# Reordering the first block of an eight-core two-layer streaming encoder: the gate projection moves ahead of attention

### What is the reference?

```python
def rec_attn_mixer(x, ...):                      # layer 0, the block that the change touches
    z = x @ w_in                                 # 2048 x 2880
    u, gate, c_q, c_kv, k_pe = split(z)          # 1024, 1024, 512, 256, 64 columns
    u_c, new_conv = causal_conv(u, conv_buf, conv_w, conv_b)           # width 4
    r, ig = sigmoid(u_c @ ga_w + ga_b), sigmoid(u_c @ gx_w + gx_b)     # 8 blocks of 128
    a = exp(-8 * r * softplus(-lam));  b = sqrt(1 - a * a) * (ig * u_c)
    h = scan(h[t] = a[t] * h[t-1] + b[t])
    rec_out = h * gelu(gate)
    q = (rms_norm(c_q, q_norm_g) @ w_uq);  q_pe, k_pe through rope
    attn_out = mla_attention(q_nope, q_pe, ckv, kpe, pos, w_uk, w_uv)  # 8 heads, chunk-causal mask
    return concat([rec_out, attn_out]) @ w_out   # 2048 x 2048

# trunk, per layer l:  mixer, then layer_norm(alpha * x + .)
#   layer 0: rec_attn_mixer, layer 1: pool_mixer
#   both: cross-attention into 256 memory tokens, then relu(x @ up)**2 @ down with hidden 8192,
#   each followed by a layer norm of alpha * x + result.  Shapes: 256 prompt rows, 32 sample rows, float32.
```

### What was edited?

The chunk order of the first block is written out as a list. The gate projection's 8 chunks come one by one between the window products of u, ahead of attention's end, and both gate tiles are transposed before the recurrence's gates; all 16 gate products of the recurrence run among attention's transposes and means. Ratio, root, scan and the product with the gate run in two halves of four channel tiles. The output projection takes the chunks of the attention rows of its first two tiles ahead of the wait for the recurrence. The softplus table moves behind the sixth convolution, and the gates' weights are loaded in two pieces. The four cut-out blocks of PE's program became functions of the same content.

```diff
+FIRST = (("ckv", 0), ("ckv", 1), ("cq", 0), ("cq", 1), ("kpe", 0), ("cq", 2), ("cq", 3), ("u", 0), ("gate", 0), ("gate", 1),
+         ("u", 1), ("gate", 2), ("gate", 3), ("u", 2), ("uq", 0), ("uq", 1), ("uq", 2), ("u", 3), ("gate", 4), ("uk", 0),
+         ("u", 4), ("gate", 5), ("u", 5), ("gate", 6), ("u", 6), ("gate", 7), ("uv", 0), ("u", 7))
+WOUT = ((0, 0), (0, 1), (1, 0), (1, 1), (0, 2), (0, 3), (1, 2), (1, 3)) + tuple((i, j) for i in (2, 3) for j in range(4))
...
-    GT = at("GT", [P, LT, OWN], "BIG", 33280)
+    GT = [at("GT0", [P, 4, OWN], "BIG", 50496), at("GT1", [P, 4, OWN], "XS", 0)]
...
+        def run_chunk(name, i, j):
+
+            t = tile[name, i]
+            c, per = tile_chunk(t, j), PLAN.tiles[t][2]
+            out = ps[0:PAIR, acc_bank(t), :]
+            if j == 0 and t >= 2:
+                pe.wait_ge(evacuated, t - 1)
+            for kk in range(4):
+                half = kk // 2
+                if kk % 2 == 0:
+                    pe.wait_ge(chunk_split, 2 * SPLIT_NUMBER[c] + half + 1)
+                x = stationary(name, i, j, kk)
+                high = WHIGH[:, high_slot(c, half), 512 * (kk % 2):512 * (kk % 2) + 512]
+                low = WLOW[:, raw_slot(c), 512 * kk:512 * kk + 512]
+                MM(out, x, high, start=(j == 0 and kk == 0), stop=False)
+                last = MM(out, x, low, start=False, stop=(j == per - 1 and kk == 3))
+                if kk % 2:
+                    last.then_inc(chunk_used, 1)
...
+        window_product("ckv", 0)
+        window_product("ckv", 1)
+        pe.wait_ge(sem("own_low"), 1)
+        run_chunk("cq", 0, 0)
+        run_chunk("cq", 0, 1)
         window_product("kpe", 0)
-        pe.wait_ge(sem("own_low"), 1)
+        run_chunk("cq", 0, 2)
+        run_chunk("cq", 0, 3)
         pe.wait_ge(sem("tables_in"), 16)
-        run_tile("cq", 0, latent_sums)
+        latent_sums()
         window_product("u", 0)
         fold_tile("cq", 0)
+        run_chunk("gate", 0, 0)
+        run_chunk("gate", 0, 1)
         window_product("u", 1)
-
-        pe.wait_ge(sem("kpe_done"), 1)
-        pe.wait_ge(sem("ckv_done"), 1)
-        pe.wait_ge(sem("past_in"), 32)
...
+        latent_rows()
+        cq_transposed()
+        run_chunk("gate", 0, 2)
+        run_chunk("gate", 0, 3)
         window_product("u", 2)
+        transpose_tile("gate", 0)
         pe.wait_ge(post_used, post["cqT", 0] + 1)
         run_tile("uq", 0)
         run_tile("uq", 1, lambda: transpose_tile("uq", 0))
         run_tile("uq", 2, lambda: transpose_tile("uq", 1))
         window_product("u", 3)
         fold_tile("uq", 2)
+        run_chunk("gate", 1, 0)
         window_product("u", 4)
-        p = post["qpe", 0]
-        free_post(p)
-        pe.wait_ge(sem("q_roped"), 1)
...
+        roped_transposed()
+        latent_queries()
+        run_chunk("gate", 1, 1)
         window_product("u", 5)
         pe.wait_ge(post_used, post["qlat", 1] + 1)
         pe.wait_ge(sem("ckn_out"), 2)
         mla_scores(0)
         mla_scores(1)
+        run_chunk("gate", 1, 2)
         window_product("u", 6)
         mla_scores(2)
         mla_scores(3)
+        run_chunk("gate", 1, 3)
         window_product("u", 7)
+        transpose_tile("gate", 1)
+        pe.wait_ge(sem("gate_w_in"), 16)
         for j in range(4):
+            gate_product(2 * j)
+            gate_product(2 * j + 1)
             mla_transposed(j)
-        pe.wait_ge(sem("gate_w_in"), 16)
-        for g in range(LT):
+        gate_product(LT)
+        gate_product(LT + 1)
+        mla_means(0)
+        for g in range(LT + 2, LT + 6):
             gate_product(g)
+        mla_means(1)
+        gate_product(LT + 6)
+        gate_product(LT + 7)
+        mla_means(2)
+        mla_means(3)
+        attention_out()
+        for i in range(2):
+            pe.wait_ge(post_used, post["attn", 1] + 1)
+            run_chunk("wout", i, 0)
+            run_chunk("wout", i, 1)
+        pe.wait_ge(sem("rec_low"), 1)
+        for i in range(2):
+            run_chunk("wout", i, 2)
+            run_chunk("wout", i, 3)
         for j in range(4):
-            mla_means(j)
...
-        for g in range(LT, 2 * LT):
-            gate_product(g)
-        run_tile("gate", 0)
-        run_tile("gate", 1, lambda: transpose_tile("gate", 0))
-        transpose_tile("gate", 1)
-        layer("wout", 4, fold_tile, needs=("attn", 1), extra=lambda: pe.wait_ge(sem("rec_low"), 1))
+            run_chunk("wout", 2, j)
+            if j < 2:
+                fold_tile("wout", j)
+        run_tile("wout", 3, lambda: fold_tile("wout", 2))
+        fold_tile("wout", 3)
         normed("ln00")
...
-        for g in range(LT):
+        evacuate("gate", 1)
+        window_out("u", 7)
+        for g in range(2 * LT):
             gate(g)
         act.wait_ge(sem("gates"), LT)
         act.wait_ge(sem("softplus"), 1)
...
-        ahead(chunk["gate", 2], 0)
         for i in range(2):
             high(post["attn", i])
-        for g in range(LT, 2 * LT):
-            gate(g)
-        act.wait_ge(sem("ratio"), 1)
-        A(RATIO[:, :, :], RATIO[:, :, :], ACT.Sqrt).then_inc(sem("ratio_root"), 1)
-        evacuate("gate", 0)
-        evacuate("gate", 1, 3)
+        for r in range(2):
+            act.wait_ge(sem("ratio"), r + 1)
+            A(RATIO[:, 4 * r:4 * r + 4, :], RATIO[:, 4 * r:4 * r + 4, :], ACT.Sqrt).then_inc(sem("ratio_root"), 1)
+        act.wait_ge(post_used, post["gate", 1] + 1)
         for i in range(2):
-            act.wait_ge(post_used, post["gate", i] + 1)
-            A(GT[:, 4 * i:4 * i + 4, :], GT[:, 4 * i:4 * i + 4, :], ACT.Gelu_apprx_tanh).then_inc(sem("gelu"), 1)
-        act.wait_ge(sem("rec"), 1)
+            A(GT[i][:, :, :], GT[i][:, :, :], ACT.Gelu_apprx_tanh).then_inc(sem("gelu"), 1)
+        ahead(chunk["wout", 1], NEXT)
+        act.wait_ge(sem("rec"), 2)
...
+        upto("wout", 1)
         convolution(7)
-        mla_transposed(2)
-        mla_transposed(3)
+        gate_rows(1)
         for j in range(4):
-            if j != 1:
-                upto("gate", max(j - 1, 0))
+            mla_transposed(j)
+        for j in range(4):
             dve.wait_ge(sem("mla_lat"), j + 1)
             V.tensor_copy(OLT[:, j, :, :], ps[:, 6 + j % 2, 0:2 * PAIR].rearrange("p (k n) -> p k n", k=2)
                           ).then_inc(sem("mla_lat_out"), 1)
 
...
+        quarter = lambda r: slice(4 * r, 4 * r + 4)
         dve.wait_ge(sem("gates"), 2 * LT)
         chain(V.tensor_tensor(GATED[:, :, :], GATED[:, :, :], UC[:, :, :], ALU.mult))
-        dve.wait_ge(sem("ratio_root"), 1)
-        chain(V.tensor_tensor(GATED[:, :, :], GATED[:, :, :], RATIO[:, :, :], ALU.mult))
-        start = GATED[:, :, H0_AT:H0_AT + 1]
-        chain(V.scalar_tensor_tensor(out=start, in0=start, scalar=prm(C_KEEP), in1=PRM[:, C_H0:C_H0 + LT].unsqueeze(2),
-                                     op0=ALU.mult, op1=ALU.add))
-        upto("gate", 4)
-        first = 0
+        for r in range(2):
+            m4 = quarter(r)
+            dve.wait_ge(sem("decay"), 4 * r + 4)
+            chain(V.tensor_tensor(DECAY_SQ[:, m4, :], DECAY[:, m4, :], DECAY[:, m4, :], ALU.mult))
+            V.scalar_tensor_tensor(out=RATIO[:, m4, :], in0=DECAY_SQ[:, m4, :], scalar=1.0, in1=RATIO[:, m4, :], op0=ALU.add,
+                                   op1=ALU.mult).then_inc(sem("ratio"), 1)
+            low(post["attn", r])
+        first, seen = 0, 0
         for columns, n in zip(RESET_COLUMNS, (6, 2)):
             part = DECAY[:, :, columns]
-            chain(V.tensor_tensor(part, part, RESET[:, first:first + n].unsqueeze(1).broadcast_to([P, LT, n]), ALU.mult))
+            seen = step(V.tensor_tensor(part, part, RESET[:, first:first + n].unsqueeze(1).broadcast_to([P, LT, n]), ALU.mult))
             first += n
-        for m in range(LT):
-            last = V.tensor_tensor_scan(UC[:, m, :], DECAY[:, m, :], GATED[:, m, :], 0.0, ALU.mult, ALU.add)
-        last.then_inc(sem("scanned"), 1)
-        dve.wait_ge(sem("scanned"), 1)
-        upto("gate", 5)
-
-        def gate_rows(i):
-            p = post["gate", i]
-            dve.wait_ge(post_ready, p + 1)
-            V.tensor_copy(GT[:, 4 * i:4 * i + 4, :], post_view(p)).then_inc(post_used, 1)
-
+        dve.wait_ge(sem("dve_step"), seen)
         dve.wait_ge(sem("last_u"), 1)
-        gate_rows(0)
-        upto("gate", 7)
-        upto("wout", 0)
-        gate_rows(1)
-        upto("wout", 1)
+        for r in range(2):
+            m4 = quarter(r)
+            dve.wait_ge(sem("ratio_root"), r + 1)
+            chain(V.tensor_tensor(GATED[:, m4, :], GATED[:, m4, :], RATIO[:, m4, :], ALU.mult))
+            start = GATED[:, m4, H0_AT:H0_AT + 1]
+            chain(V.scalar_tensor_tensor(out=start, in0=start, scalar=prm(C_KEEP),
+                                         in1=PRM[:, C_H0 + 4 * r:C_H0 + 4 * r + 4].unsqueeze(2), op0=ALU.mult, op1=ALU.add))
+            for m in range(4 * r, 4 * r + 4):
```

(231 more changed lines are left out.)

36 lines of the change are left out of this document (5 added, 31 removed).

### What did one profiled run look like?

One profiled execution on the slowest core, in us unless ns is written; L12 is line 12 of the kernel. 1 busy time (PEld: TensorE's weight loads), 2 busy tenths in 40 slices (PEclk: granted clock), 3 DMA queues, 4 the chain that ended last, 5 costly groups with the idle time before them and its releaser, 6 DMA issues.

```text
span 1482.2 us, 14765 instructions; the slowest of 8 cores (1473.9 to 1482.2 us)
## 1 busy us (share of the span) xinstructions
PE 1234.9 (83%) x5382; PEld 819.8 (55%) x5382; DVE 1220.9 (82%) x1295; ACT 1006.4 (68%) x1213; POOL 85.0 (6%) x92
## 2 busy tenths in 40 slices
PE   5999698999977999878788759999879877888785
PEld 5787455676545676654344436676545544544442
DVE  5677899987998987877888789878999878878777
ACT  4546677766866886766666538767868777766664
POOL 1000300002002000010000030002030000000000
PEclk9999798999989999989999979999989999999998
DMA  9982899998999999999999999998999999999994
GB/s 287 342 289 85 268 337 348 346 348 294 326 342 345 317 339 341 331 352 344 346 343 349 344 346 336 348 324 274 340 344 344 344 339 344 344 343 346 333 348 165
DMA packets 38492, 478.90 MB, mean 323 GB/s; under 512 B 4562, under 2 KB 4690, under 8 KB 6850
## 3 DMA queue, kind: packets, MB, share of 16 engines
q1 hardware_dynamic: 36000, 463.52, 91.1%
q0 software_dynamic: 2160, 14.01, 2.9%
q10 hardware_dynamic: 260, 0.43, 0.1%
HBM read 476.00 MB, written 1.95 MB: 322 GB/s over the span
## 4 chain that ended last, share of the span: by engine, by line
DMA 33%; DVE 30%; PE 29%; ACT 5%; issue 2%; POOL 1%; SPq 1%; ACTq 0%; DVEq 0%
DMA RAW<-in_w_layer 27%; DVE WLOW L1097 23%; PE ps L425 8%; PE ps L426 7%; ACT WHIGH L782 3%; DMA RAW<-in_w_pool 2%; PE ps L717 2%; DMA RAW<-in_w_mem_out 2%; PE ps L695 2%; PE ps L521 1%; PE ps L522 1%; PE ps L523 1%; DVE X L1172 1%; DVE X L1167 1%; PE ps L496 1%
## 5 line engine op out<-in xcount | busy, mean ns | idle before, releaser
L1097 DVE TENSOR_TENSOR WLOW<-RAW,WHIGH 128x1024 fp32r<-128x1024 f32 x874 | 1023.4, 1232 | 151.0 <-ACT WHIGH L782 150.6
L782 ACT ACTIVATE WHIGH<-RAW 128x1024 fp32r<-128x1024 f32 x874 | 856.2, 1047 | 215.8 <-DMA RAW<-in_w_layer 180.6
L425 PE MATMUL ps<-WHIGH,QS 128*104 128x512 f32 x720 | 310.8, 432 | 66.9 <-DVE WLOW L1097 58.0
L426 PE MATMUL ps<-WLOW,QS 128*104 128x512 f32 x720 | 293.5, 408 | 0.0
L425 PE MATMUL ps<-WHIGH,HS 128*104 128x512 f32 x512 | 230.2, 450 | 73.4 <-DVE WLOW L1097 70.6
L425 PEld LDWEIGHTS ps<-WHIGH,QS 128*104 128x104 f32 x720 | 126.4, 176 | 166.4 <-DVE WLOW L1097 91.7
L426 PE MATMUL ps<-WLOW,HS 128*104 128x512 f32 x512 | 212.5, 415 | 0.0
L425 PEld LDWEIGHTS ps<-WHIGH,HS 128*104 128x104 f32 x512 | 91.7, 179 | 183.7 <-DVE WLOW L1097 143.1
L426 PEld LDWEIGHTS ps<-WLOW,QS 128*104 128x104 f32 x720 | 126.6, 176 | 35.4
L425 PE MATMUL ps<-WHIGH,XS 128*104 128x512 f32 x304 | 131.9, 434 | 15.8 <-DVE WLOW L1097 11.6
L426 PE MATMUL ps<-WLOW,XS 128*104 128x512 f32 x304 | 125.3, 412 | 0.0
(11 more groups left out here) (199 smaller groups left out, 953.7 us busy)
## 6 DMA issues: line engine op xcount, KB each, us to landing
RAW<-in_w_layer SPq DMA_DIRECT2D x160, 2048.0 KB, 27.9
RAW<-in_w_memory SPq DMA_DIRECT2D x32, 2048.0 KB, 20.5
RAW<-in_w_first SPq DMA_DIRECT2D x42, 1024.0 KB, 13.3
RAW<-in_w_mem_out SPq DMA_DIRECT2D x4, 2048.0 KB, 16.7
MEM_V<-in_mem_v POOLq DMA_DIRECT2D x2, 2048.0 KB, 15.2
MEM_KT<-in_mem_kt POOLq DMA_DIRECT2D x2, 2048.0 KB, 15.8
RAW<-in_w_pool SPq DMA_DIRECT2D x2, 2048.0 KB, 30.1
XW_RAW<-in_x_window SPq DMA_DIRECT2D x4, 520.0 KB, 9.7
```

Source lines behind the costliest of these rows:

```text
L425: MM(out, x, high, start=(j == 0 and kk == 0), stop=False)
L426: last = MM(out, x, low, start=False, stop=(j == per - 1 and kk == 3))
L782: A(WHIGH[:, high_slot(c1, half), 0:width], RAW[:, raw_slot(c1), half * width:(half + 1) * width], ACT.Copy).then_inc(chunk_high, 1)
L1097: V.tensor_tensor(WLOW[:, raw_slot(c1), cols], RAW[:, raw_slot(c1), cols], WHIGH[:, high_slot(c1, half), 0:width].bitcast(f32), ALU.subtra ...
```

### What were the times without the change?

| what | value |
|---|---|
| time of the kernel, median of 3 (lowest to highest) | 1485.24 us (1481.41 to 1510.65) |
| span of the profiled execution, slowest core (all cores) | 1482.2 us (1473.9 to 1482.2) |
| PE busy | 1234.9 us, 83% |
| DVE busy | 1220.9 us, 82% |
| ACT busy | 1006.4 us, 68% |
| DMA moved | 478.90 MB, mean 323 GB/s |
| chain that ended last | DMA 33%, DVE 30%, PE 29%, ACT 5% |

### What happened to the run time?

The kernel now needs 0.84% more time.

The changed kernel is slower by 0.8%: 1503.99 us median against 1501.4 us of the kernel before timed beside it, 20 runs of each, and a ratio of 1.0084 with a 95% interval of 1.0061 to 1.0108, about 12.6 us. The ratio compares undisturbed executions of both, so it is not the quotient of the two medians.

A forecast was written before the change was run, and what follows sets the result against it. The kernel was taken to stream weights, pausing for long only in the first block, whose gain reaches the end. Idle TensorE time of 12 us less a 7 us new wait gives 1485 - 5 = 1480 us, range 1465 to 1490 us.

The forecast's parts named there:

- TensorE's idle time behind attention: First block, 150 to 190 us: TensorE idle 2.23 + 3.36 + 2.46 + 4.17 = 12.2 us, taken as what can be gained.
- the 5 us of gain: Layer norm near 230 us ends 12 - 7 = 5 us earlier, passed by the weight stream to the end.
- the 7 us said to come back: After attention, two output chunks split ahead, then the recurrence's steps in series: TensorE idle an estimated 7 us.
- The change removed no work: Whole kernel: the change was said to remove no matmul and no byte.
- the pause of the stream: Weight transfers pause for long in the first block alone; DMA share 0.01 from 130 to 140 us, no slot free.
- The block's delay does reach the end: First block to kernel end: the end moves by about what the block gives the weight stream, forecast as 5 us.
- The danger that was named: Among u products, VectorE and ScalarE hold TensorE repeatedly: some 20 us less the 5, giving 1500 us; no separate chance.

### Why was the prediction wrong?

The prediction was 1480 us, with 1465 to 1490 us as the range: 5 us faster than 1485, on the ground that TensorE's idle time behind attention (12 us) could be won and only 7 us would come back as a new wait for the recurrence. The kernel became 0.8% slower, about 12.6 us; the measured ratio makes 1498 us of the 1485 us that the prediction started from. Two steps failed: a wait that stood in no term, which is the loss, and the 5 us of gain, which did not appear even without that wait.

**The main cause is a wait that the sum did not hold: VectorE stands 14.7 to 16.1 us on seven cores, 9.8 us on the eighth, for the load of the layer norm's residual rows X**, because GpSimd issues it late; the weight splits behind it stand with it. On core 0, X's load left GpSimd at 177.73 us before and at 197.60 us after the change. With X's load alone put ahead of the gains' broadcasts in the changed kernel, the ratio went from 1.0084 (1.0061 to 1.0108) to 0.9986 (0.9942 to 1.003) and the end of the output projection from a median of 233.6 us to 219.9 us. The same edit in the kernel before gave 1.0005 (0.9965 to 1.0045), and X made late in the kernel before, by nine extra broadcasts, gave 1.0058 (1.0025 to 1.0091) with 6.5 to 11.6 us of the same wait, though some 2.4 us of its delay are splits that the extra broadcasts slowed. So such a wait alone makes most of a loss of this kind, and with the wait gone the changed kernel shows no loss. Of the 16.1 us on core 0 VectorE would have stood 2.3 us for TensorE in any case, so the wait is worth about 13.8 us there, and 13.7 us is what the block's end came forward.

**Where the wait came from.** The prediction followed TensorE, VectorE and ScalarE and left out GpSimd, which is busy 6% of the span. Its queue runs in order: wait for the scan, stores, gains, eight broadcasts, X. The change moved the gate projection away from between the scan and the product with the gate. On core 0 the broadcasts start at 182.19 us instead of 168.48, and last 15.58 us instead of 8.65. VectorE comes to the first use of X at about the same time in both kernels: 191.70 us on core 0 before, and 192.5 us after (208.64 less the wait of 16.14). The slack was used up, and more.

**Broadcasts that grew longer.** In the changed kernel they run against an unbroken row of splits (VectorE's subtraction for half a weight chunk), each of which reads two tiles in SBUF. Eight broadcasts take 7.6 to 9.9 us over the cores before, 12.1 to 15.9 us after. The Trainium skill, page "SBUF — State Buffer", section "Who interferes with whom", says that "A DVE instruction with two SBUF inputs contends with a GpSimd instruction that reads SBUF". The traces agree, and show it in two forms. Broadcasts, then the splits beside them, in the changed kernel on core 0 and on core 1 (least, median, most, in ns):

```profile
L1094 POOL PARTITION_BROADCAST GB<-GB x8: 797/797/10968, 182.2 to 197.0; - x8
L1158 DVE TENSOR_TENSOR WLOW<-RAW,WHIGH x8: 1208/1210/1211, 182.2 to 190.2; 128x1024 fp32r<-128x1024 f32 x8
L1094 POOL PARTITION_BROADCAST GB<-GB x8: 934/1738/1740, 179.1 to 189.5; - x8
L1158 DVE TENSOR_TENSOR WLOW<-RAW,WHIGH x6: 1675/1676/1679, 180.9 to 188.9; 128x1024 fp32r<-128x1024 f32 x6
```

On core 0, and on six more, one broadcast lasts until the row of splits ends (10.3 to 11.3 us) and the splits keep 1.21 us. On core 1 the two take turns: a broadcast takes 1.74 us and a split 1.68. There X's load leaves sooner (191.06 us) and the wait is 9.8 us, but VectorE takes 20.8 us from the product with the gate to that wait, 14 splits and little else, where the other cores take 17.0. The mean over all 874 splits (1232 and 1231 ns) hides this.

**The step that failed besides: idle TensorE time taken for time that can be won (12 - 7 = 5 us).** With X early the reordered kernel is within its interval of the kernel before; that interval alone would leave room for 5 us, but the first block ends at the same time: the last tile's statistics, the layer norm's first step, start at a median of 219.9 us against 219.3 (219.0 with X early in the kernel before, on the same chip). The term that was mis-sized is the 7 us said to come back. TensorE's idle time from 150 to 190 us fell only from a median of 12.1 us to 9.6 with X early, and up to 220 us it is 36.3 us before and 36.6 us with X early, so all that was won came back.

Two things stayed as they were. The product with the gate starts at a median of 175.4 us before, 175.1 us in the changed kernel and 175.2 us with X early: attention now ends later (VectorE's last copy of its means at a median of 158.6 us instead of 136.0), and the gate projection no longer stands behind it. And behind that product VectorE has the same work. On core 0 it makes 30 half-chunk splits between it and the last tile's residual in the kernel before, and 4 + 10 + 4 + 6 + 6 = 30 in the reordered one with X early: 30 x 1.14 = 34 us of splits, and with the rest VectorE is busy 39.8 of 42.9 us before and 39.3 of 44.8 us with X early. The change did free VectorE, but ahead of that product: from 140 to 160 us it is idle for a median of 10.9 us instead of 4.3. No more of the output projection was split in that time, two chunks in both kernels.

**What held.** The change removed no work, and the pause of the stream moved and stayed about as long: 0.41, 0.00, 0.01 and 0.55 of DMA share in the four stretches of 10 us from 130 to 170 us on core 6. The block's delay does reach the end, nearly whole in the change: 233.6 - 219.3 = 14.3 us at the last residual's statistics, 12.6 us in the time; of the 13.3 us by the extra broadcasts 9 us arrived, with an interval of 4 to 14 us. The danger that was named, that VectorE and ScalarE would hold TensorE again and again among the products of u, the recurrence's input projection, and the time be 1500 us, did not come: on core 0 TensorE is busy 18.9 of 20 us from 80 to 100 us against 20.0 before, but 56.3 of 60 us from 100 to 160 us against 53.5. That the measured time lies near 1500 us is chance, as its cause is another.

**What stays open.** How much of the 19.9 us by which X's load is later costs which part of the wait was not run apart: 13.7 us of it is the later start of the broadcasts, 6.9 us their length, less 0.6 us that GpSimd used to wait for the product. Why the broadcasts stand still on seven cores and take turns with the splits on the eighth no run settles. Nor was it tried to split more of the output projection in VectorE's free time behind attention.

### What carries over to other kernels?

Before work is moved out from between two events, list what every in-order queue does between them, the small ones too: a queue that is busy 6% of the span lived in the gap that the change closed. A load that a full engine will wait for goes ahead of work whose result is needed some 25 us later, and here that is one moved line. Idle time of one engine is a gain only if the engine that feeds it has less to do there; count the feeder's instructions between the two fixed points. Here they were 30 splits in both orders, on an engine busy nine tenths of the time, and the block ended at the same time.

### What was not expected of the hardware?

A broadcast on GpSimd that meets VectorE's row of two-input subtractions can stand still for a whole group of them. With X loaded first in the kernel before, the eight broadcasts lie wholly in the output projection's splits, and take 23.2 to 30.0 us over the eight cores, against 7.6 to 9.9 us in the kernel before; on core 7 a single one takes between 0.8 and 9.9 us:

```profile
L1033 POOL PARTITION_BROADCAST GB<-GB x8: 797/1692/9872, 188.1 to 210.4; - x8
```

It cost no time that shows there (ratio 1.0005): the gains are first used at 219.91 us on that core, and VectorE's way from the product with the gate to the first residual takes a median of 16.0 us instead of 15.5. In the other form, with turns taken, VectorE pays too: a split takes 1.68 us instead of 1.21. Spans on GpSimd are rough in a profile; here the next instruction in its queue bears them out, for the following load was issued at 217.88 us, at the end of a group that began at 188.08 us.
